# A decoder layer's expert pass: which engine subtracts v's low parts, and where the last tile is routed

## The chip, the cores and the metric

The kernel runs on one core of one Trainium2 chip. The metric is the time of one execution on the device in microseconds, the median of several runs.

## What is computed

One decoder layer on 512 tokens of width 1024: attention of two kinds, an output projection, and then a feed-forward part in which each token picks 128 of 16384 single-neuron experts (8 heads, the best 16 pairs of two keys each). The attention part is not touched here. The expert part is:

```python
def chunk(args):
    hx, e, g = args                       # tokens, their 128 experts, their gates
    act = jax.nn.gelu(jnp.einsum('cd,ced->ce', hx, u[e]), approximate=False)
    return jnp.einsum('ce,ced->cd', g * act, v[e])
```

where `e` and `g` come from top-16 searches over two sets of 128 key scores for each head and a top-16 search over the 256 sums of the winners.

## The kernel before

The 512 tokens are four tiles of 128. Three of them (384 tokens, `DT`) are computed densely: the activation of all 16384 experts on TensorE, multiplied by a gate matrix that is zero where a token did not pick the expert. The fourth tile (`GT`) is computed by fetching: for each of its 128 slots (`SLOTS`) GpSimd fetches one row of u, later of v, per token by an indirect DMA, and VectorE takes the row dots (`dot`) and accumulates (`accumulate`).

`experts` is the pass over u, 128 tiles of 128 experts. TensorE multiplies tile `i` with the 384 tokens, ScalarE applies gelu, SyncE stores the result and loads later tiles. Up to tile 63 (`WHOLE`) TensorE works on raw float32; from 64 on each tile is split in a high part (ScalarE, `u_hi`) and a low part (VectorE, `rest`), three products each, and TensorE waits for `lo_ok`. In the same pass the gate matrix is built for the three dense token tiles, one after the other, in stretches of 40 tiles that begin at `TURN_AT` = 18, 68, 111 (the third is shorter): for most tiles of a stretch VectorE makes one-hot matrices (`hots`), TensorE multiplies them (`gates`) and ScalarE evicts them. Behind the last eviction of the first stretch, in tile 57, ScalarE issues two stores of 4 MB each of the finished gates (line 1435), and its queue stands until they are accepted. Tiles without gates in a stretch are every fifth (73, 78 and so on).

VectorE's order in this pass is written out by hand (lines 1543 to 1566): for tile `i` first `hots`, then `rest`, then routing steps, then dots, and `slots` where a stretch begins. How many routing steps and dots are done by tile `i` is read from piecewise linear tables, `STEPS_AT` and `DOTS_AT`, by `due`. A token tile is routed in 8 heads of 4 steps; behind the 32nd step comes `pick` (15 instructions on 128x2048 elements and less), which makes the indices. Each dot frees one of 7 row buffers and so lets GpSimd fetch the next row (line 1379, waits for `dot_ok`).

`combine` is the pass over v, again 128 tiles, two buffers (`c` = tile modulo 2). For tile `j`: SyncE loads v, the activations and the gates (`load`, released by `vlo_ok` and `wa_ok`); ScalarE makes `v_hi` once TensorE is through with tile `j-2`, then `wa_hi`; VectorE makes `wa` (the product of activations and gates, lines 1748 and 1749) and `wa_lo` (line 1759); `v_lo` is made by VectorE for even tiles (line 1755) and by GpSimd for odd ones (line 1699); TensorE (`tile`, line 1806) waits for `v_lo` and `wa_lo` and does 18 matmuls. Behind each tile VectorE accumulates one fetched row (line 1770). GpSimd's queue holds, for each odd tile, the subtraction and behind it two fetches (line 1690), three rows ahead in a ring of 5. In the middle of the pass SyncE also loads the three other rows of x2 and the final gain (lines 1673, 1674).

Of the kernel before, what the change touches and what calls it, by code (L numbers as in the profile page):

```python
# [26 lines left out]
F32 = mybir.dt.float32  # L27
# [4 lines left out]
ALU = mybir.AluOpType  # L32
# [5 lines left out]
S = 512  # L38
QT = S // P
KD = D // P  # L40
# [27 lines left out]
PH = 8  # L68
GT = QT - 1
DT = GT * P  # L70
SLOTS = PH * TOPK
# [1063 lines left out]
def peer_scores(nc, io, m, psum):  # L1135

    with ExitStack() as ctx:
# [81 lines left out]
        def _(pe):  # L1219
# [22 lines left out]
N_TILES = NKEYS  # L1242
ROUNDS = N_TILES // 2
# [6 lines left out]
V_RING = 5  # L1250
ORDER = (0, 2, 1)
WHOLE = 64
TURN_AT = (18, 68, 111)
STRETCH = 40
RESTS = (5, 10)
TAIL_QUADS = 2
EARLY_DOTS = 6
DOTS_AT = ((TURN_AT[0], EARLY_DOTS), (TURN_AT[0] + STRETCH, 76), (TURN_AT[1], 94), (TURN_AT[1] + STRETCH - 2, SLOTS))
STEPS_AT = (((TURN_AT[0], 0), (TURN_AT[0] + STRETCH - 4, PH * 4)),
            ((TURN_AT[0] + STRETCH, 0), (TURN_AT[1], 16), (TURN_AT[1] + STRETCH - 6, PH * 4)))  # L1260


def chunk_at(ch):
# [17 lines left out]
def due(points, i):  # L1281

    if i <= points[0][0]:
        return points[0][1]
    for (a, x), (b, y) in zip(points, points[1:]):
        if i <= b:
            return x + -(-(y - x) * (i - a) // (b - a))
    return points[-1][1]
# [17 lines left out]
def experts(nc, io, m, psum):  # L1306

    with ExitStack() as ctx:
# [130 lines left out]
        def _(dve):  # L1439
# [4 lines left out]
            def pick(part):  # L1444

                cpos = m.cpos[:, :, :].rearrange("p h k -> p (h k)")
                cols = slice(part * SLOTS, (part + 1) * SLOTS)
                dve.tensor_scalar(m.rc[:, 0, :], cpos, 4, None, ALU.logical_shift_right)
                dve.tensor_copy(m.wheref[:, :, :, :], m.where[:, :, :, :])
                link(dve.tensor_scalar(m.rc[:, 1, :], cpos, 15, None, ALU.bitwise_and))  # L1450
                link(dve.tensor_copy(m.rcf[:, :, :], m.rc[:, :, :]))
                for c in range(2):
                    link(dve.tensor_tensor(m.pick[:, :, :], m.rcf[:, c, :].unsqueeze(2).to_broadcast([P, SLOTS, TOPK]),
                                           m.iota[:, :].unsqueeze(1).to_broadcast([P, SLOTS, TOPK]), ALU.is_equal))
                    p4 = m.pick[:, :, :].rearrange("p (h k) a -> p h k a", h=PH)
                    link(dve.tensor_tensor(p4, p4, m.wheref[:, c].unsqueeze(2).to_broadcast([P, PH, TOPK, TOPK]),
                                           ALU.mult))
                    link(dve.tensor_reduce(m.routed[:, c, cols], m.pick[:, :, :], X, ALU.add))
                dve.tensor_tensor(m.routed[:, 2, cols].rearrange("p (h k) -> p h k", h=PH), m.ctop[:, :, :],
                                  m.ctop[:, :, 0:1].to_broadcast([P, PH, TOPK]), ALU.subtract).then_inc(routed_ok, 1)  # L1460
# [82 lines left out]
            for i in range(TURN_AT[0], N_TILES):  # L1543
# [12 lines left out]
                for ch in range(2):  # L1556
                    while step[ch] < due(STEPS_AT[ch], i):
                        route(dve, chain, m, ORDER[ch + 1], step[ch] // ROUTE_STEPS, step[ch] % ROUTE_STEPS)
                        step[ch] += 1
                        if step[ch] == PH * ROUTE_STEPS:  # L1560
                            pick(1)
                while s < due(DOTS_AT, i):
                    dot(s)
# [54 lines left out]
def combine(nc, io, m, psum):  # L1618

    with ExitStack() as ctx:  # L1620
        sb = m.scratch().take

        def sem(name):
            return ctx.enter_context(nc.semaphore(name))

        hi = sb("v_hi", [P, 2, D], F32R)
        lo = sb("v_lo", [P, 2, D], F32R)
# [5 lines left out]
        raw = sb("v_raw", [P, 2, D])  # L1633
# [8 lines left out]
        vhi_ok, wa_ok, wahi_ok, walo_ok, o_mm = (  # L1642
            sem("vhi_ok"), sem("wa_ok"), sem("wahi_ok"), sem("walo_ok"), sem("o2_mm"))
        vlo_ok = [sem("vlo_ok0"), sem("vlo_ok1")]
        vg_in = [sem(f"vg_in{k}") for k in range(V_RING)]
        acc_ok = sem("acc_ok")
        t_mm, f_add, f_sq, f_var, f_std, f_rs, f_ok, f_out = (
            sem("tile_mm"), sem("f_add"), sem("f_sq"), sem("f_var"), sem("f_std"), sem("f_rs"), sem("f_ok"), sem("f_out"))
# [34 lines left out]
        @block.gpsimd  # L1683
        def _(pool):
            def gather(s):

                k = s % V_RING
                if s >= V_RING:
                    pool.wait_ge(acc_ok, s - V_RING + 1)
                pool.indirect_dma_start(out=v_rows[k][:, :], out_offset=None, in_=io.v,  # L1690
                                        in_offset=bass.IndirectOffsetOnAxis(ap=m.eid[:, s:s + 1], axis=0)
                                        ).then_inc(vg_in[k], 16)

            ahead = V_RING - 2
            for j in range(N_TILES):
                if j % 2 == 1:
                    pool.wait_ge(vhi_ok, j + 1)
                    src = m.v_first[:, 1, :, DT:S] if j == 1 else raw[:, 1, :].rearrange("p (k n) -> p k n", k=KD)
                    pool.tensor_tensor(lo[:, 1, :].rearrange("p (k n) -> p k n", k=KD), src,  # L1699
                                       hi[:, 1, :].bitcast(F32).rearrange("p (k n) -> p k n", k=KD), ALU.subtract  # L1700
                                       ).then_inc(vlo_ok[1], 1)
                if j == 1:
                    pool.wait_ge(vlo_ok[1], 1)
                    for c in range(2):
                        pool.wait_ge(m.a_out[c], 16 * ROUNDS)
                    for s in range(ahead + 1):
                        gather(s)
                if 1 <= j < SLOTS - ahead:
                    gather(j + ahead)

        @block.scalar
        def _(act):
# [27 lines left out]
        @block.vector  # L1740
        def _(dve):
            def weigh(j):
                c = j % 2
                dve.wait_ge(ag_in[c], 32 * (j // 2) + 32)
                if j >= 2:
                    dve.wait_ge(walo_ok, j - 1)
                    dve.wait_ge(wahi_ok, j - 1)
                dve.tensor_tensor(wa[:, c, 0:CHUNK], acts[:, c, 0:CHUNK], gates[:, c, :], ALU.mult)  # L1748
                dve.tensor_tensor(wa[:, c, CHUNK:DT].rearrange("p (o t) -> p o t", o=2),  # L1749
                                  acts[:, c, CHUNK:DT].rearrange("p (o t) -> p o t", o=2), m.dense[:, :, j, :],  # L1750
                                  ALU.mult).then_inc(wa_ok, 1)
                if c == 0:
                    dve.wait_ge(vhi_ok, j + 1)
                    src = m.v_first[:, 0, :, DT:S] if j == 0 else raw[:, 0, :].rearrange("p (k n) -> p k n", k=KD)
                    dve.tensor_tensor(lo[:, 0, :].rearrange("p (k n) -> p k n", k=KD), src,  # L1755
                                      hi[:, 0, :].bitcast(F32).rearrange("p (k n) -> p k n", k=KD), ALU.subtract
                                      ).then_inc(vlo_ok[0], 1)
                dve.wait_ge(wahi_ok, j + 1)
                dve.tensor_tensor(wa_lo[:, c, :], wa[:, c, :], wa_hi[:, c, :].bitcast(F32), ALU.subtract  # L1759
                                  ).then_inc(walo_ok, 1)  # L1760

            def accumulate(s):

                k = s % V_RING
                dve.wait_ge(vg_in[k], 16 * (s // V_RING) + 16)
                if s:
                    dve.wait_ge(acc_ok, s)
                else:
                    dve.wait_ge(x2_in, 16)
                return dve.scalar_tensor_tensor(out=x2[:, GT, :], in0=v_rows[k][:, :], scalar=m.coef[:, s:s + 1],  # L1770
                                                in1=x2[:, GT, :], op0=ALU.mult, op1=ALU.add)

            for j in range(N_TILES):
                weigh(j)
                ins = accumulate(j).then_inc(acc_ok if j < SLOTS - 1 else f_add, 1)
            dve.wait_ge(rest_in, 32)

            def add(t):

                dve.wait_ge(t_mm, t + 1)  # L1780
                xt = x2[:, t, :].rearrange("p (b n) -> p b n", b=2)
                dve.tensor_tensor(xt, psum[:, 2 * t:2 * t + 2, :], xt, ALU.add).then_inc(f_add, 1)  # L1782

            for i, t in enumerate(order):
                if i + 1 < QT:
                    add(order[i + 1])
                dve.wait_ge(f_sq, i + 1)
                dve.tensor_scalar(stat[:, 1, t:t + 1], stat[:, 0, t:t + 1], 1.0 / D, EPS, ALU.mult, ALU.add
                                  ).then_inc(f_var, 1)
                dve.wait_ge(f_std, i + 1)  # L1790
                dve.reciprocal(stat[:, 3, t:t + 1], stat[:, 2, t:t + 1]).then_inc(f_rs, 1)
                dve.wait_ge(f_rs, i + 1)
                dve.scalar_tensor_tensor(out=x2[:, t, :], in0=x2[:, t, :], scalar=stat[:, 3, t:t + 1], in1=fg[:, :],  # L1793
                                         op0=ALU.mult, op1=ALU.mult).then_inc(f_ok, 1)
# [284 lines left out]
```

## Time and profile before

| | us |
|---|---|
| median of 3 runs | 1981.46 |
| lowest and highest | 1968.76, 1995.77 |
| profiled execution, its own time | 1936.32 |
| its span, first to last instruction | 1934.1 |
| TensorE busy | 1783.6 (92%) |
| VectorE busy | 1379.6 (71%) |
| ScalarE busy | 634.6 (33%) |
| GpSimd busy | 484.5 (25%) |
| first product of a tile in the pass over v, alone, median (line 1748, 128x128) | 0.293 |
| second product, alone, median (line 1749, 128x256) | 0.414 |
| accumulation, mean (line 1770, 128x1024) | 1.279 |

The page gives busy times, the chain of work that ended last and the costliest groups; the trace gives every instruction with its start, duration, and, in brackets, how long the engine had stood idle before it and what released it. Matmuls are pipelined, so distances between starts tell more than durations. "issue" as a releaser means that the profile shows none.

### The profile page before, as it was taken

What the parts mean: (1) busy time and instruction counts of PE and PEld (TensorE: products, weight loads), DVE (VectorE), ACT (ScalarE), POOL (GpSimd) and SP (SyncE); (2) the same over time, 40 slices, a digit from 0 to 9 for tenths busy, and PEclk for the clock granted to TensorE, in tenths of its full rate; (3) what the DMA queues carried; (4) which work ended last, traced back from release to release, by engine and by line L of the source; (5) the groups of instructions that cost most, each with busy time, mean ns of one, the idle gap of its engine ahead of it and who ended that gap; (6) DMA issues with size and microseconds to landing.
All of it is one profiled execution on the core that took longest, in us unless ns stands there. A gap on an engine that the chain in (4) does not pass through costs nothing. (4 is left out here: it accounts for less than half of the span.)

```text
span 1934.1 us, 26535 instructions
## 1 busy us (share of the span) xinstructions
PE 1783.6 (92%) x8905; PEld 1386.8 (72%) x8905; DVE 1379.6 (71%) x3293; ACT 634.6 (33%) x998; POOL 484.5 (25%) x369
## 2 busy tenths in 40 slices
PE   7999999987998999999679997998999998999997
PEld 6876676676885566665369997897777776777775
DVE  2445456545678968788568888486788887888887
ACT  3433343342221022222024443454333332333333
POOL 0100000011001034343321110001454554455552
PEclk9986999989999999999899998998999999999999
DMA  6520000022224589887987783445778888888885
GB/s 222 197 77 23 1 1 1 1 80 87 87 65 150 158 265 306 301 275 239 355 272 224 240 247 121 131 129 190 279 283 288 303 287 301 287 305 293 302 286 213
DMA packets 215116, 380.76 MB, mean 197 GB/s; under 512 B 16707, under 2 KB 148099, under 8 KB 214892
## 3 DMA queue, kind: packets, MB, share of 16 engines
q1 hardware_dynamic: 159840, 226.40, 35.7%
q0 software_dynamic: 37952, 143.18, 20.9%
q10 hardware_dynamic: 17228, 9.98, 1.7%
q8 instruction: 51, 0.84, 0.2%
q14 instruction: 45, 0.37, 0.1%
HBM read 340.66 MB, written 41.98 MB: 198 GB/s over the span
## 5 line engine op out<-in xcount | busy, mean ns | idle before, releaser
L1806 PE MATMUL psum<-v_hi,wa_hi 128*128 128x512 f32 x768 | 309.1, 403 | 42.0 <-DVE wa_lo L1759 32.8
L1806 PE MATMUL psum<-v_lo,wa_hi 128*128 128x512 f32 x768 | 301.6, 393 | 0.0
L1806 PE MATMUL psum<-v_hi,wa_lo 128*128 128x512 f32 x768 | 301.0, 392 | 0.0
L1379 POOL DMA_INDIRECT u_rows<-u,eid x128 | 155.8, 1217 | 404.9 <-DVE sdot L1501 368.9
L1699 POOL TENSOR_TENSOR v_lo<-v_raw,v_hi 128x1024 fp32r<-128x1024 f32 x63 | 161.4, 2562 | 255.9 <-ACT v_hi L1721 255.9
L1806 PEld LDWEIGHTS psum<-v_hi,wa_hi 128*128 128x128 f32 x768 | 145.4, 189 | 97.7 <-DVE wa_lo L1759 36.0
L1721 ACT ACTIVATE v_hi<-v_raw 128x1024 fp32r<-128x1024 f32 x126 | 133.5, 1059 | 247.8 <-PE psum L1806 204.4
L103 PE MATMUL psum<-h_hi,u_hi 128*128 128x384 f32 x512 | 180.8, 353 | 29.4 <-DVE u_lo L1507 29.4
L1584 PE MATMUL psum<-h_raw,u_raw 128*128 128x384 f32 x512 | 174.5, 498 | 24.6 <-ACT act_out L1395 17.4
L1759 DVE TENSOR_TENSOR wa_lo<-wa,wa_hi 128x384 fp32r<-128x384 f32 x128 | 151.0, 1180 | 42.8 <-ACT wa_hi L1723 37.5
L103 PE MATMUL psum<-h_lo,u_hi 128*128 128x384 f32 x512 | 175.9, 344 | 0.0
L103 PE MATMUL psum<-h_hi,u_lo 128*128 128x384 f32 x512 | 175.8, 343 | 0.0
L1584 PE MATMUL psum<-h_raw,v_first 128*128 128x384 f32 x512 | 171.8, 492 | 0.0
L1770 DVE SCALAR_TENSOR_TENSOR x_back<-v_rows,sdot,x_back 128x1024 f32<-128x1024 f32 x128 | 163.7, 1279 | 8.7 <-DMA v_rows<-v,eid 8.7
L1806 PEld LDWEIGHTS psum<-v_hi,wa_lo 128*128 128x128 f32 x768 | 145.5, 190 | 31.6
L1806 PEld LDWEIGHTS psum<-v_lo,wa_hi 128*128 128x128 f32 x768 | 145.7, 190 | 28.5
L1584 PEld LDWEIGHTS psum<-h_raw,u_raw 128*128 128x128 f32 x512 | 98.1, 195 | 90.7 <-issue 29.3
L1395 ACT ACTIVATE act_out<-psum 128x384 f32<-128x384 f32 x128 | 61.6, 482 | 303.3 <-PE psum L1584 267.5
L1501 DVE CUSTOM_DVE_ANT_0 u_rows<-u_rows,h_tok 128x1024 f32<-128x1024 f32 x128 | 153.0, 1221 | 2.3
L1584 PEld LDWEIGHTS psum<-h_raw,v_first 128*128 128x128 f32 x512 | 96.7, 192 | 64.3 <-issue 1.7
L1690 POOL DMA_INDIRECT v_rows<-v,eid x128 | 129.9, 1015 | 30.8 <-issue 22.3
L103 PEld LDWEIGHTS psum<-h_hi,u_hi 128*128 128x128 f32 x512 | 99.4, 194 | 31.6 <-DVE u_lo L1507 31.6
(288 smaller groups left out, 3130.4 us busy)
## 6 DMA issues: line engine op xcount, KB each, us to landing
v_raw<-v SPq DMA_DIRECT2D x126, 512.0 KB
u_raw<-uT SPq DMA_DIRECT2D x66, 512.0 KB
v_first<-uT SPq DMA_DIRECT2D x62, 512.0 KB
acts<-act_out SPq DMA_DIRECT2D x128, 192.0 KB
acts_in<-acts SPq DMA_DIRECT2D x128, 192.0 KB, 3.6
wq_raw<-wq SPq DMA_DIRECT2D x16, 512.0 KB, 3.6
gates<-dense ACTq DMA_DIRECT2D x2, 4096.0 KB, 38.5
gates_in<-gates SPq DMA_DIRECT2D x128, 64.0 KB, 4.6
```

Of the source, the lines that this page charges most:

```text
L103: mm = pe.matmul(bank, w[:, k, :], x[:, k, :], start=(i == 0), stop=(i == n - 1))
L1379: pool.indirect_dma_start(out=m.u_rows[:, k, :], out_offset=None, in_=io.u, in_offset=bass.IndirectOffsetOnAxis(ap=m.eid[:, s:s + 1], axis ...
L1395: act.activation(act_out[:, c, :], psum[:, c, 0:DT], ACT.Gelu).then_inc(a_ok, 1)
L1501: dve.tensor_tensor_reduce(m.u_rows[:, k, :], m.u_rows[:, k, :], m.h_tok[:, :], 1.0, 0.0, ALU.mult, ALU.add, m.sdot[:, s:s + 1]).then_inc( ...
L1584: mm = pe.matmul(psum[:, c, 0:DT], raw(i)[:, k, :], m.h_raw[:, k, :], start=(k == 0), stop=(k == KD - 1))
L1690: pool.indirect_dma_start(out=v_rows[k][:, :], out_offset=None, in_=io.v, in_offset=bass.IndirectOffsetOnAxis(ap=m.eid[:, s:s + 1], axis=0 ...
L1699: pool.tensor_tensor(lo[:, 1, :].rearrange("p (k n) -> p k n", k=KD), src, hi[:, 1, :].bitcast(F32).rearrange("p (k n) -> p k n", k=KD), A ...
L1721: act.activation(hi[:, c, :], raw[:, c, :], ACT.Copy).then_inc(vhi_ok, 1)
L1759: dve.tensor_tensor(wa_lo[:, c, :], wa[:, c, :], wa_hi[:, c, :].bitcast(F32), ALU.subtract).then_inc(walo_ok, 1)
L1770: return dve.scalar_tensor_tensor(out=x2[:, GT, :], in0=v_rows[k][:, :], scalar=m.coef[:, s:s + 1], in1=x2[:, GT, :], op0=ALU.mult, op1=AL ...
L1806: mm = pe.matmul(psum[:, 2 * t + b, :], w[:, c, ts], v[:, c, bs], start=(first and n == 0), stop=(last and n == 2), skip_group_check=True)
```

## The change

In `experts` the two tables change: dots reach 78 instead of 76 by tile 58, then 80 instead of 94 by tile 68, and 128 by tile 106 as before. Routing of the last token tile goes from step 0 at tile 58 straight to step 32 at tile 74, where before it reached step 16 at tile 68 and step 32 by tile 102. In `combine` VectorE makes `v_lo` of every tile; GpSimd's queue holds only the fetches, each released by the accumulation that frees its buffer; and VectorE accumulates row `j-1` behind tile `j`, with the last row behind the loop.

```diff
-DOTS_AT = ((TURN_AT[0], EARLY_DOTS), (TURN_AT[0] + STRETCH, 76), (TURN_AT[1], 94), (TURN_AT[1] + STRETCH - 2, SLOTS))
+DOTS_AT = ((TURN_AT[0], EARLY_DOTS), (TURN_AT[0] + STRETCH, 78), (TURN_AT[1], 80), (TURN_AT[1] + STRETCH - 2, SLOTS))
 STEPS_AT = (((TURN_AT[0], 0), (TURN_AT[0] + STRETCH - 4, PH * 4)),
-            ((TURN_AT[0] + STRETCH, 0), (TURN_AT[1], 16), (TURN_AT[1] + STRETCH - 6, PH * 4)))
+            ((TURN_AT[0] + STRETCH, 0), (TURN_AT[1] + 6, PH * 4)))
...
-            ahead = V_RING - 2
-            for j in range(N_TILES):
-                if j % 2 == 1:
-                    pool.wait_ge(vhi_ok, j + 1)
-                    src = m.v_first[:, 1, :, DT:S] if j == 1 else raw[:, 1, :].rearrange("p (k n) -> p k n", k=KD)
-                    pool.tensor_tensor(lo[:, 1, :].rearrange("p (k n) -> p k n", k=KD), src,
-                                       hi[:, 1, :].bitcast(F32).rearrange("p (k n) -> p k n", k=KD), ALU.subtract
-                                       ).then_inc(vlo_ok[1], 1)
-                if j == 1:
-                    pool.wait_ge(vlo_ok[1], 1)
-                    for c in range(2):
-                        pool.wait_ge(m.a_out[c], 16 * ROUNDS)
-                    for s in range(ahead + 1):
-                        gather(s)
-                if 1 <= j < SLOTS - ahead:
-                    gather(j + ahead)
+            for c in range(2):
+                pool.wait_ge(vlo_ok[c], 1)
+                pool.wait_ge(m.a_out[c], 16 * ROUNDS)
+            for s in range(SLOTS):
+                gather(s)
...
-                if c == 0:
-                    dve.wait_ge(vhi_ok, j + 1)
-                    src = m.v_first[:, 0, :, DT:S] if j == 0 else raw[:, 0, :].rearrange("p (k n) -> p k n", k=KD)
-                    dve.tensor_tensor(lo[:, 0, :].rearrange("p (k n) -> p k n", k=KD), src,
-                                      hi[:, 0, :].bitcast(F32).rearrange("p (k n) -> p k n", k=KD), ALU.subtract
-                                      ).then_inc(vlo_ok[0], 1)
+                dve.wait_ge(vhi_ok, j + 1)
+                src = m.v_first[:, c, :, DT:S] if j < 2 else raw[:, c, :].rearrange("p (k n) -> p k n", k=KD)
+                dve.tensor_tensor(lo[:, c, :].rearrange("p (k n) -> p k n", k=KD), src,
+                                  hi[:, c, :].bitcast(F32).rearrange("p (k n) -> p k n", k=KD), ALU.subtract
+                                  ).then_inc(vlo_ok[c], 1)
...
             for j in range(N_TILES):
                 weigh(j)
-                ins = accumulate(j).then_inc(acc_ok if j < SLOTS - 1 else f_add, 1)
+                if j:
+                    accumulate(j - 1).then_inc(acc_ok, 1)
+            accumulate(SLOTS - 1).then_inc(f_add, 1)
```

## Rows read from the trace of the kernel before

**Rows 1.** Busy time by stretch, us: PE, PEld, DVE, ACT, POOL, clock, DMA share, GB/s
```profile
597.00:1337.40 740.40, 685.23 (x3721) 532.88 (x3721) 586.86 (x1676) 233.26 (x302) 156.63 (x130) 0.96 0.71 228
1337.40:1922.10 584.70, 547.11 (x2304) 431.41 (x2304) 476.31 (x575) 200.29 (x258) 293.51 (x192) 0.99 0.81 289
```

**Rows 2.** Timeline, pass over v, tiles 34 to 36: start, duration, instruction, idle before
```profile
1496.60 1.21 DVE L1755 TENSOR_TENSOR v_lo<-v_raw,v_hi 128x1024 fp32r<-128x1024 f32 x1
1497.74 0.55 DVE L1759 TENSOR_TENSOR wa_lo<-wa,wa_hi 128x384 fp32r<-128x384 f32 x1
...
1499.20 0.39 PE L1806 MATMUL psum<-v_hi,wa_hi 128*128 128x512 f32 x1
...
1499.46 1.06 ACT L1721 ACTIVATE v_hi<-v_raw 128x1024 fp32r<-128x1024 f32 x1 [2.21 <-PE psum L1806]
...
1500.60 2.59 POOL L1699 TENSOR_TENSOR v_lo<-v_raw,v_hi 128x1024 fp32r<-128x1024 f32 x1 [3.63 <-ACT v_hi L1721]
...
1501.49 2.12 DVE L1759 TENSOR_TENSOR wa_lo<-wa,wa_hi 128x384 fp32r<-128x384 f32 x1 [0.59 <-ACT wa_hi L1723]
...
1503.66 0.50 PE L1806 MATMUL psum<-v_hi,wa_hi 128*128 128x512 f32 x1 [0.22 <-issue]
...
1507.87 0.39 PE L1806 MATMUL psum<-v_hi,wa_hi 128*128 128x512 f32 x1
```

**Rows 3.** Timeline, pass over v: VectorE at its start, TensorE in its middle
```profile
1346.07 1.28 DVE L1770 SCALAR_TENSOR_TENSOR x_back<-v_rows,sdot,x_back 128x1024 f32<-128x1024 f32 x1 [8.74 <-DMA v_rows<-v,eid]
...
1639.09 0.79 PE L1806 MATMUL psum<-v_hi,wa_hi 128*128 128x512 f32 x1 [5.72 <-DVE wa_lo L1759]
```

**Rows 4.** Waits in the pass over v: us in total, times, longest
```profile
ACT v_hi L1721 <- DMA v_raw<-v: 43.0, 19, 5.8
```

**Rows 5.** Timeline of TensorE, pass over u: tiles 60, 64, 68 to 71, 101
```profile
955.77 10.69 PE L1584 MATMUL psum<-h_raw,u_raw 128*128 128x384 f32 x26 [17.41 <-ACT act_out L1395]
...
981.12 0.45 PE L103 MATMUL psum<-h_hi,u_hi 128*128 128x384 f32 x1 [2.41 <-DVE u_lo L1507]
...
1005.29 0.44 PE L103 MATMUL psum<-h_hi,u_hi 128*128 128x384 f32 x1 [1.41 <-DVE u_lo L1507]
...
1009.57 0.49 PE L1595 MATMUL psum<-eye,routed 128*128 128x128 f32 x3
1015.48 0.69 PE L103 MATMUL psum<-h_hi,u_hi 128*128 128x384 f32 x1 [5.42 <-DVE u_lo L1507]
...
1023.10 0.42 PE L103 MATMUL psum<-h_hi,u_hi 128*128 128x384 f32 x1
...
1028.02 0.42 PE L103 MATMUL psum<-h_hi,u_hi 128*128 128x384 f32 x1
...
1183.92 0.69 PE L103 MATMUL psum<-h_hi,u_hi 128*128 128x384 f32 x1 [12.67 <-DVE u_lo L1507]
```

**Rows 6.** Timeline of ScalarE's queue at the store of the gates
```profile
929.09 25.94 ACTq L1435 DMA_DIRECT2D gates<-dense  x2
```

**Rows 7.** DMA queues, 929 to 943 us, then 943 to 955 us: packets, MB, share
```profile
q0 software_dynamic: 857, 3.12, 58.1%
q10 hardware_dynamic: 2761, 1.41, 33.3%
q1 hardware_dynamic: 295, 0.75, 14.3%
...
q10 hardware_dynamic: 5229, 2.67, 73.5%
q0 software_dynamic: 499, 1.78, 36.3%
```

**Rows 8.** Timeline of VectorE, pass over u: two steps, then pick, dot, hots, rest
```profile
921.82 0.29 DVE L1111 MAX8 best<-ps_late 128x8 f32<-128x128 f32 x1
...
924.69 1.23 DVE L1501 CUSTOM_DVE_ANT_0 u_rows<-u_rows,h_tok 128x1024 f32<-128x1024 f32 x1
...
1164.75 0.22 DVE L1448 TENSOR_SCALAR rc<-cpos 128x128 uint32<-128x128 uint32 x1
...
1179.83 1.22 DVE L1501 CUSTOM_DVE_ANT_0 u_rows<-u_rows,h_tok 128x1024 f32<-128x1024 f32 x1
...
1182.65 1.22 DVE L1507 TENSOR_TENSOR u_lo<-u_raw,u_hi 128x1024 fp32r<-128x1024 f32 x1
```

## The prediction

> **What bounds the kernel now.** I read the busy times by stretch first, then the gaps in front of TensorE in time order, then, for each kind of gap, what the releasing engine was doing, and last the DMA rows.
>
> The two passes take 740.4 and 584.7 us of the span, and TensorE is busy for 685.2 and 547.1 of them [rows 1]. So TensorE is the bound, and what can be won lies in its idle time, about 55 us in the pass over u and 38 us in the pass over v, and in nothing that another engine merely does faster.
>
> In the pass over v look at one pair of tiles [rows 2]. Tile 34 starts at 1499.20, tile 35 at 1503.66, tile 36 at 1507.87: the odd tile comes 4.46 us after the even one, the next even one only 4.21 us after it. The rows between show why. TensorE has finished tile 33 when ScalarE begins v_hi at 1499.46 (1.06 us). GpSimd then takes 2.59 us for v_lo. VectorE's wa_lo starts inside that time and takes 2.12 us, where the one before, with GpSimd quiet, took 0.55 us. It ends together with the start of tile 35. So every odd tile is released by the chain v_hi, v_lo on GpSimd, wa_lo held up, and an even tile is not.
>
> In the pass over u four gaps carry the argument [rows 5]: 17.41 us ahead of tile 60 (TensorE wants act_out, and ScalarE stands in its queue for 25.94 us at the store of the gates [rows 6]), some 34.4 us for the five tiles 64 to 68 (981.12 to 1015.48) where 4.28 us each would be 21.4, with a last gap of 5.42 us at the first gates of the second stretch, and 12.67 us at tile 101, where VectorE runs the whole of pick in one piece [rows 8].
>
> **The pass over v, part by part.** Removed: 64 GpSimd subtractions of 2.59 us. Added: 64 on VectorE at 1.21 us [rows 2]. VectorE's work for a tile is then 0.29 + 0.42 for the two products (their unhindered times, from the table of the profile), 1.21, 0.55 and 1.28 us, together 3.75 us, below the 4.21 us of TensorE, so VectorE doesn't become the bound. The chain behind the end of the tile two before is v_hi 1.06, v_lo 1.21, wa_lo 0.55 and about 0.4 us of handovers: 3.2 us, where TensorE needs 4.21 us for the tile between. The odd tile is no longer waited for, with 1.0 us to spare. All 128 tiles should then come at the pitch of the even ones: 128 x 4.21 = 538.9 us.
>
> What has to be added to that. The first tile after a long stop is slow: 7.62 us where its neighbour takes 4.92 [rows 5], 2.7 us. At the start VectorE now does the whole of tile 1 before it waits for the first fetched row, which before held it for 8.74 us until 1346.07 [rows 3]; two slow tiles from 1337.4 end about 1348, the row comes about 1345.5 and VectorE needs 1.28 + 0.7 + 1.21 + 0.55 us for tile 2, so about 1 us is left of that wait. In the middle the load of x2 and of the final gain stands in SyncE's queue ahead of v's next tile and stops TensorE for 5.72 us [rows 3]. That load stays; v_lo of odd tiles being 1.4 us faster, and the margin of 1.0 us behind it, take it down to about 3.0, and again 2.7 us for the slow tile. Sum 538.9 + 2.7 + 1.0 + 3.0 + 2.7 = 548.3, against 584.7: 36.4 us gained. The last accumulation moves behind tile 127, two of them (2.6 us) instead of one; but wa_lo of that tile is now ready 1 us before TensorE wants it, so I take the tail at nothing, and at 1.3 us if that lead is missing.
>
> The fetches. GpSimd issues the same 128, and one no longer stands behind an arithmetic instruction. The new order lets a fetch go as soon as a buffer is free, so it leads its use by four to five tiles instead of three to four; rows come no later than now. What is new is the demand: 289 GB/s at a share of 0.81 over 584.7 us [rows 1] becomes 289 x 584.7 / 548.3 = 308 GB/s at 0.86. Of this stage's loads ScalarE has already waited for v_raw 43.0 us, 19 times, 5.8 us at most [rows 4]. These loads are released by v_lo and gain 1.2 us on odd tiles, which pays for the shorter pitch. I take nothing for it, and as its bound the rival below.
>
> **The pass over u.** The work is the same, 128 dots, 64 steps and a pick for each token tile; only their places move. Costs: a dot 1.14, hots 1.68 (together 2.82, from 1179.83 to 1182.65), rest 1.14, two steps 2.87 (921.82 to 924.69), pick 15.08 us (1164.75 to 1179.83) [rows 8].
>
> Between the stretches, tiles 59 to 63, before has 9 dots and after has 1. Each dot lets GpSimd fetch a row, and the rows compete with the store of the gates. The store's packets went through at 2761 / (14 x 0.333) = 592 per us of their own share in the first stretch and at 5229 / (12 x 0.735) = 593 in the second [rows 7]. ScalarE came free after these 7990 packets, 13.5 us of their own time; the rest of 25.9 us were others. Of the others SyncE's loads stay (0.143 x 14 = 2.0 us), and of 857 + 499 packets of rows those that were asked for before the store stay, about 1.4 rows of some 6 per 8.1 us, 1.9 us. So ScalarE comes free after 17.4 instead of 25.9 us: 8.5 us off the gap of 17.41. The bound below is nothing (the store limited by itself), above 12.
>
> Tiles 64 to 68: rest and two steps are 4.0 us a tile, under TensorE's 4.28 (1005.29 to 1009.57). One dot at tile 64 makes 5.1 us to tile 65, then 4 x 4.28, then the 5.9 us from 1009.57 to 1015.48, which stay: 28.1 against 34.4, 6.3 us gained.
>
> Tiles 69 to 75: with gates VectorE has 1.68 + 1.14 + 2.87 and one or two dots, 6.8 or 8.0 us where TensorE needs 4.92 (1023.10 to 1028.02). After the start of tile 69 tile 70 comes at 8.0, 71 at 14.8, 72 at 21.7, 73 (no gates) at 28.0, 74 at 34.8, and then pick runs in tile 74: tile 75 at 34.8 + 2.87 + 15.08 + 1.14 + 1.68 + 1.14 = 56.7. Before this takes 7.62 + 3 x 4.92 + 4.28 + 4.92 = 31.6 us. Lost 25.1. After tile 75 VectorE has 1.68 + 1.14 + 1.26 x 1.14 = 4.3 us a tile, under 4.92, and tile 101 loses its 12.67 us: net 12.4 lost. Slow tiles after the long stops are two in either kernel.
>
> The pass over u: -8.5 - 6.3 + 12.4 = -2.4 us. Two large moves nearly cancel.
>
> **The sum.** 36.4 + 2.4 = 38.8 us off 1936.32 us, the profiled execution's own time (its span is 1934.1), gives 1897.5. The runs shown have a median of 1981.46, 45 us more than the profiled one; nothing in the profile says where these lie, so I carry the difference and not the ratio: 1981.46 - 38.8 = 1942.7 us.
>
> **What a page says of the exclusive access.** On wa_lo the row shows 2.12 us while GpSimd subtracts and 0.55 without [rows 2]. The Trainium skill, SBUF — State Buffer, section "Who interferes with whom", has it that a VectorE instruction with two inputs in SBUF and a GpSimd instruction that reads SBUF exclude each other for the whole instruction. It adds that writing descriptors for a fetch is not held up by such a VectorE instruction. By the first the trace agrees; by the second GpSimd's remaining work is safe beside a busier VectorE, which is what speaks against the rival on the slow side.
>
> **The rivals.** *DMA becomes the bound of the pass over v* (0.18). For: 308 GB/s asked, 43.0 us of waits for v_raw now. Against: the share is only 0.81. If the pass can't go above 298 GB/s, 3% over now, it takes 584.7 x 289 / 298 = 567 us, 18 us gained, with the pass over u 20: 1961 us. *The store doesn't come free earlier* (0.14). For: its packets are small and could be limited by themselves. Then the pass over u loses 6.1 us, and the whole gains 30: 1951 us. *The change of v_lo does nothing* (0.05): VectorE's in-order queue puts wa, v_lo, wa_lo behind v_hi, and a late landing of the gates would hold all three; then only the pass over u is left, within 2 to 6 us of now: 1979 to 1988 us. *Slower: VectorE waits for fetched rows* (0.03). Accumulation stands in order ahead of the next tile's products. If a fetch took GpSimd longer than a tile's 4.21 us, because VectorE is now busy nearly all the time, each tile would take as long as a fetch; at 4.9 us the pass is 627 us, 42 slower: 2021 us. Now GpSimd is busy 293.5 us in the pass [rows 1] and the 64 subtractions are 166 of them, so a fetch takes 1.0 us, and it would have to grow fourfold. The forecast itself has 0.60.
>
> **How the numbers follow.** Faster by over 2% (about what a measurement of this kernel can tell from no change) means below 1941.8 us, more than 39.6 us gained. The forecast lies at 38.8, on the edge. Its own range is 1922 to 1955: up by a store that frees at 12 us and middle and start stops that vanish (3.5 + 7.7 us more, and some tenths per tile where a tile follows without any gap), down by a third of the gain in pitch, 12 us. A little over half of 0.60 (0.34), and 0.08 of the spread of the first two rivals, is below the edge: 0.42 faster. Slower by over 2% are the slow rival, 0.03, and 0.02 of the case in which v_lo does nothing and tile 75's stall is larger than computed: 0.05. The rest, 0.53, is within 2%. Range 1922 to 1966, which takes in the first two rivals and leaves out the last two.
>
> **What would show it.** In the pass over v: wa_lo at 0.55 us everywhere, the odd tile 4.2 us behind the even one, the pass 548 us long, v_lo on GpSimd gone. In the pass over u: ScalarE's 25.9 us at the store become 17, tile 69 starts 28 us after tile 64, a gap of 17 us at tile 75 in place of 12.7 at tile 101. It is wrong if ScalarE's waits for v_raw grow far over 43 us, or if the gap at the store stays 17 us.

## The result and the profile after

| | before | after |
|---|---|---|
| median of the comparison, us | 1952.90 (10 runs) | 1911.05 (10 runs) |
| lowest and highest | 1927.52, 1995.77 | 1881.76, 1932.25 |
| profiled execution, its own time | 1936.32 | 1917.94 |
| its span | 1934.1 | 1916.1 |

The ratio is 0.9792, 95% interval 0.9721 to 0.9863: the kernel is faster, and whether by 2% or less the interval leaves open. Predicted were 1942.7 us, 1922 to 1966; the median lies 11 us below the lower end. One thing has to be known to read these times: executions of either kernel spread over 50 to 70 us, the long ones are those with a low mean granted clock of TensorE (before, measured again beside the experiments: 1928 to 1936 us at 0.956 to 0.961, 1968 to 1981 at 0.938 to 0.930; after: 1882 to 1883 us at 0.961 to 0.962, 1931 to 1932 at 0.932 to 0.933), and a ratio is formed without the long ones, while a median is over all.

**Where the profiled executions differ.** I cut both spans at the first product of the pass over u and at the first matmul of the pass over v.

| us | up to the pass over u | pass over u | pass over v, to the end | span |
|---|---|---|---|---|
| before | 596.7 | 740.7 | 596.6 | 1934.1 |
| after | 632.6 | 735.1 | 548.3 | 1916.1 |
| difference | +35.9 | -5.6 | -48.3 | -18.0 |

The two passes gained 53.9 us, and 35.9 of them don't show in this span, because the part ahead of the change, whose code is the same, was longer. Busy time by stretch in that part, kernel before (columns as in [rows 1]):

```profile
0.00:200.00 200.00, 183.25 (x904) 144.00 (x904) 85.55 (x202) 70.11 (x125) 8.05 (x21) 0.86 0.37 125
200.00:300.00 100.00, 99.75 (x585) 69.14 (x585) 54.06 (x214) 36.49 (x110) 4.79 (x6) 1.00 0.00 1
300.00:596.70 296.70, 267.68 (x1394) 209.11 (x1393) 168.77 (x617) 90.65 (x196) 21.24 (x22) 0.96 0.16 52
```

And the changed kernel:

```profile
0.00:200.00 200.00, 182.68 (x890) 142.16 (x891) 85.19 (x201) 68.80 (x122) 8.02 (x21) 0.86 0.37 125
200.00:300.00 100.00, 100.00 (x381) 65.01 (x381) 32.84 (x129) 24.73 (x73) 0.00 (x0) 0.64 0.00 1
300.00:632.60 332.60, 303.31 (x1613) 235.78 (x1613) 191.18 (x701) 104.30 (x236) 26.02 (x28) 0.96 0.15 47
```

The first 200 us agree to 14 matmuls. From 200 to 300 us TensorE is busy throughout in both, but at a mean of 0.64 of full speed it gets 381 matmuls through instead of 585. The mean hides two levels. From 200 to 270 us the changed kernel runs at 0.50, 1.2 GHz, and from 280 us at 1.00, 2.4 GHz:

```profile
200.00:270.00 70.00, 70.00 (x215) 44.44 (x215) 18.94 (x74) 14.36 (x43) 0.00 (x0) 0.50 0.00 1
```

Both executions fell to the lower level between 170 and 180 us, where TensorE was busy for 8.1 of 10 us (27 and 29 matmuls); the kernel before was back at 1.00 by 200 us. In the passes themselves the clock is nearly the same in both, 0.97 and 0.99 against 0.96 and 0.99 in [rows 1], so these can be compared directly. The two passes of the changed kernel (the second row ends with the start of the last matmul, as in [rows 1]):

```profile
632.60:1367.70 735.10, 684.99 (x3721) 532.76 (x3721) 587.05 (x1677) 233.36 (x302) 157.71 (x129) 0.97 0.72 230
1367.70:1903.50 535.80, 526.67 (x2304) 434.77 (x2304) 443.14 (x638) 196.96 (x256) 130.94 (x128) 0.99 0.92 315
```

Against [rows 1] the matmuls of the pass over v take 535.8 instead of 584.7 us. TensorE is busy for all but 9 us of them, where it stood for 38. The work behind them grew from 12.0 to 12.6 us.

**The pass over v, tiles 32 to 34.** Timeline of the changed kernel; the rows that answer to [rows 2]:

```profile
1499.73 0.94 POOL L1690 DMA_INDIRECT v_rows<-v,eid  x1 [3.21 <-DVE x_back L1758]
...
1500.58 1.23 DVE L1743 TENSOR_TENSOR v_lo<-v_raw,v_hi 128x1024 fp32r<-128x1024 f32 x1
...
1501.72 0.55 DVE L1747 TENSOR_TENSOR wa_lo<-wa,wa_hi 128x384 fp32r<-128x384 f32 x1
...
1503.37 0.39 PE L1796 MATMUL psum<-v_hi,wa_hi 128*128 128x512 f32 x1
...
1507.45 0.39 PE L1796 MATMUL psum<-v_hi,wa_hi 128*128 128x512 f32 x1
...
1511.53 0.39 PE L1796 MATMUL psum<-v_hi,wa_hi 128*128 128x512 f32 x1
```

wa_lo takes 0.55 us and ends 1.1 us before TensorE wants it. Both pitches are 4.08 us, not 4.21. The difference is in the first matmuls of a tile: the first takes 0.39 us here and 0.50 us for the odd tile in [rows 2], which TensorE had waited for. The tile that starts after a stop is itself 0.13 us longer, and the prediction had read its pitch off just such a tile.

Timeline of TensorE in the changed kernel, tiles 2, 3 and 64, 65, the stops that remain:

```profile
1380.33 0.50 PE L1796 MATMUL psum<-v_hi,wa_hi 128*128 128x512 f32 x1 [2.53 <-DVE wa_lo L1747]
...
1384.55 0.39 PE L1796 MATMUL psum<-v_hi,wa_hi 128*128 128x512 f32 x1
...
1640.46 0.79 PE L1796 MATMUL psum<-v_hi,wa_hi 128*128 128x512 f32 x1 [6.32 <-DVE wa_lo L1747]
...
1646.66 0.39 PE L1796 MATMUL psum<-v_hi,wa_hi 128*128 128x512 f32 x1
```

Tile 2 shows the same thing inside this kernel: it waited, its first matmul took 0.50, and tile 3 comes 4.22 us later. The middle stop is 6.32 us, where it was 5.72 [rows 3]: it didn't shrink. Behind it tile 64 takes 6.20 us, and its row shows why it is slow: the granted clock is 0.65 of full speed.

```profile
1640.46:1646.66 6.20, 6.20 (x18) 4.96 (x19) 5.02 (x8) 0.52 (x1) 3.76 (x2) 0.65 0.71 224
```

Waits in the pass over v, with the row that answers to [rows 4]:

```profile
DVE wa L1737 <- DMA gates_in<-gates: 62.2, 92, 7.5
ACT v_hi L1710 <- DMA v_raw<-v: 59.4, 21, 7.9
...
PE psum L1796 <- DVE wa_lo L1747: 13.5, 4, 6.3
```

ScalarE waits longer for v (59.4 us against 43.0), at a DMA share of 0.92. Yet TensorE waits for wa_lo only four times, 13.5 us in all.

**The pass over u.** The rows of the changed kernel that answer to [rows 6] and [rows 5]: the store in ScalarE's queue, then TensorE at tiles 60, 64, 69 and 75.

```profile
962.40 17.05 ACTq L1435 DMA_DIRECT2D gates<-dense  x2
```
```profile
980.19 13.42 PE L1584 MATMUL psum<-h_raw,u_raw 128*128 128x384 f32 x32 [8.56 <-ACT act_out L1395]
1006.41 0.68 PE L103 MATMUL psum<-h_hi,u_hi 128*128 128x384 f32 x1 [2.48 <-DVE u_lo L1507]
...
1034.90 0.69 PE L103 MATMUL psum<-h_hi,u_hi 128*128 128x384 f32 x1 [5.42 <-DVE u_lo L1507]
...
1091.75 0.69 PE L103 MATMUL psum<-h_hi,u_hi 128*128 128x384 f32 x1 [15.22 <-DVE u_lo L1507]
```

The store holds ScalarE 17.05 instead of 25.94 us, and the gap behind it is 8.56 instead of 17.41. Tile 69 comes 28.49 us after tile 64, tile 75 comes 56.85 us after tile 69, with a gap of 15.22 us ahead of it. The gap at tile 101 is gone.

### The profile page after: what moved, and what is told of

Same layout as the page of the kernel before. It is cut to its first block and busy times, and to the rows that moved or that the text cites. A ratio compares the mean times of both kernels' runs of the same rounds, so it can differ in the third digit from the quotient of the medians.

```text
span 1916.1 us, 26537 instructions
## 1 busy us (share of the span) xinstructions
PE 1798.0 (94%) x8905; PEld 1410.5 (74%) x8905; DVE 1347.7 (70%) x3357; ACT 632.2 (33%) x998; POOL 322.7 (17%) x305
## 5 line engine op out<-in xcount | busy, mean ns | idle before, releaser
L1796 PE MATMUL psum<-v_hi,wa_hi 128*128 128x512 f32 x768 | 300.8, 392 | 13.5 <-DVE wa_lo L1747 13.5
L1743 DVE TENSOR_TENSOR v_lo<-v_raw,v_hi 128x1024 fp32r<-128x1024 f32 x126 | 154.1, 1223 | 21.2 <-ACT v_hi L1710 19.5
L809 ACT ACTIVATE pr<-sc,top 128x128 f32<-128x128 f32 (+1 forms) x96 | 53.9, 562 | 163.6 <-DVE top L899 128.4
```

What stands on the lines that cost most here:

```text
L809: act.activation(pr[:, s % RING, 0:w], sc[:, s % RING, 0:w], ACT.Exp, bias=top[:, s, 0:1], scale=-1.0, accum_out=sums[:, s, 0:1]).then_inc ...
L1743: dve.tensor_tensor(lo[:, c, :].rearrange("p (k n) -> p k n", k=KD), src, hi[:, c, :].bitcast(F32).rearrange("p (k n) -> p k n", k=KD), AL ...
L1796: mm = pe.matmul(psum[:, 2 * t + b, :], w[:, c, ts], v[:, c, bs], start=(first and n == 0), stop=(last and n == 2), skip_group_check=True)
```

## The experiments

All lengths of a pass are cut as in the table above, from the profiled execution; medians stand beside the median of the kernel before on the same chip. Where no ratio stands, the runs gave no interval. The medians are of 4 to 10 executions that spread as above (e7's profiled one took 1874.45 us), so the readings go by the lengths of the passes. How far those can be trusted, one code shows: the changed kernel, e2, e3 and e7 have the same pass over u and take 735.1, 735.3, 734.8 and 734.6 us, but the kernel before and e1, also with one and the same pass over u, take 740.7 and 737.9.

| us | pass over u | pass over v | median, before | ratio, 95% interval |
|---|---|---|---|---|
| e1 combine alone | 737.9 | 549.1 | 1906.58, 1935.11 | |
| e2 tables alone | 735.3 | 596.8 | 1931.55, 1935.11 | 1.0011 (0.9978 to 1.0045) |
| e3 GpSimd makes v_lo again | 734.8 | 591.5 | 1931.49, 1935.11 | 0.9990 (0.9943 to 1.0036) |
| e4 old places of the steps | 724.2 | 553.7 | 1879.83, 1935.11 | 0.9710 (0.9612 to 0.9808) |
| e5 31 steps by tile 63 | 723.8 | 551.5 | 1882.63, 1934.11 | 0.9701 (0.9629 to 0.9773) |
| e6 and pick in parts | 710.1 | 549.0 | 1874.58, 1934.11 | |
| e7 x2 in parts | 734.6 | 543.5 | 1902.06, 1934.11 | |
| e8 store in eight parts | 724.3 | 548.5 | 1872.35, 1934.11 | 0.9679 (0.9623 to 0.9736) |
| e10 halves apart | 724.1 | 548.2 | 1871.85, 1935.54 | 0.9667 (0.9590 to 0.9745) |
| e9 all edits | 710.5 | 546.9 | 1872.43, 1935.54 | 0.9565 (0.9466 to 0.9664) |
| e11 all, 24 steps early | 697.5 | 543.9 | 1848.68, 1947.64 | 0.9519 (0.9465 to 0.9572) |

### The two halves of the change

e1 is the changed kernel with the two tables of before (below), e2 the kernel before with the two new tables.

```diff
 # e1
+DOTS_AT = ((TURN_AT[0], EARLY_DOTS), (TURN_AT[0] + STRETCH, 76), (TURN_AT[1], 94), (TURN_AT[1] + STRETCH - 2, SLOTS))
+            ((TURN_AT[0] + STRETCH, 0), (TURN_AT[1], 16), (TURN_AT[1] + STRETCH - 6, PH * 4)))
```

> The kernel before with only the edits of combine. Theory: the gain sits in the pass over v, because the chain v_hi, v_lo on GpSimd, wa_lo held up released every odd tile. Then the pass over v (first matmul to the end of the span, 596.6 us before, 548.3 after) comes out at 548 to 550 us, tiles 4.08 us apart, and the pass over u stays at 740.7 us. The whole is 46 to 49 us below before. Rival: the two edits help each other (the pass over v is short only because the pass over u leaves other things behind): 560 us or more for the pass over v.

> The kernel before with only the two tables. Theory: two large moves nearly cancel in the pass over u: gap at the store of the gates 8.6 us instead of 17.4, tiles 64 to 68 in 28.5 us instead of 34.4, tiles 69 to 74 in 57 instead of 31.5, gap at tile 101 gone. The pass over u is 735 us (740.7 before), the pass over v unchanged at 596.6 us to the end of the span; the whole 3 to 7 us below before, inside the noise of the clock. Rival: the tables alone make it slower, by 6 us or more, since VectorE's overload weighs more without the rest.

The gap at the store (timeline of TensorE) in e1, then in e2, and in e2 the one at tile 75:

```profile
955.77 13.09 PE L1584 MATMUL psum<-h_raw,u_raw 128*128 128x384 f32 x32 [16.54 <-ACT act_out L1395]
```
```profile
944.29 8.15 PE L1584 MATMUL psum<-h_raw,u_raw 128*128 128x384 f32 x15 [8.26 <-ACT act_out L1395]
...
1056.06 0.69 PE L103 MATMUL psum<-h_hi,u_hi 128*128 128x384 f32 x1 [16.82 <-DVE u_lo L1507]
```

The halves add up: 737.9 and 549.1 in the one, 735.3 and 596.8 in the other. Nearly the whole gain is the pass over v. The tables are worth 3 to 5 us in the pass over u, which is little more than the 2.8 us between the kernel before and e1, and by e2's interval nothing that shows in the time.

What each table is worth alone needs the next experiments. That the places of the dots set the time of the store is seen in all traces: with the old ones it holds ScalarE for 25.94 us (before) and 25.05 (e1), with the new ones, in the seven kernels that keep the two halves together, for 16.52 to 17.97.

### VectorE's subtraction, or the order of the queues

e3 keeps the new tables and the later accumulation, but gives v_lo of odd tiles back to GpSimd, with the fetches paced as before.

```diff
+                if j % 2 == 1:
+                    pool.wait_ge(vhi_ok, j + 1)
+                    src = m.v_first[:, 1, :, DT:S] if j == 1 else raw[:, 1, :].rearrange("p (k n) -> p k n", k=KD)
+                    pool.tensor_tensor(lo[:, 1, :].rearrange("p (k n) -> p k n", k=KD), src,
+                                       hi[:, 1, :].bitcast(F32).rearrange("p (k n) -> p k n", k=KD), ALU.subtract
+                                       ).then_inc(vlo_ok[1], 1)
...
```

> The changed kernel, but GpSimd subtracts v_lo of the odd tiles again and paces the fetches as before; only the accumulation stays one tile later. Theory (the exclusive access and the 2.5 us on GpSimd): odd tiles stay 4.3 to 4.5 us behind even ones and wa_lo of odd tiles 2.1 to 2.5 us, only the wait at the start (5 to 6 us) is gained; pass over v to the end of the span 585 to 592 us. Rival (the order of accumulation and the freer fetches made the gain): 548 to 555 us and tiles 4.1 us apart.

Waits of VectorE and TensorE around the start (timeline of e3, first VectorE, then TensorE), and the busy times of its pass:

```profile
1340.33 1.28 DVE L1770 SCALAR_TENSOR_TENSOR x_back<-v_rows,sdot,x_back 128x1024 f32<-128x1024 f32 x1 [5.86 <-DMA v_rows<-v,eid]
```
```profile
1343.81 0.50 PE L1808 MATMUL psum<-v_hi,wa_hi 128*128 128x512 f32 x1 [2.99 <-DVE wa_lo L1759]
```
```profile
1330.70:1922.30 591.60, 548.02 (x2304) 431.69 (x2304) 482.97 (x587) 204.35 (x266) 301.94 (x192) 0.98 0.80 289
```

The pass takes 591.5 us. Against e2's 596.8 the order alone gives 5.3 us; against the changed kernel's 548.3 the subtraction gives 43.2. In these 43.2 us the fetches are also freed from their places behind the subtractions, but VectorE waits for a fetched row only once in e3, the 5.86 us above (7.1 us in the changed kernel), so that is no rival. With the subtraction on GpSimd the even-to-odd pitch is 4.5 us again, and the odd-to-even one 4.22.

### The pass over u: steps and pick

e4 is the changed kernel with the old places of the routing steps. e5 puts 31 of them before tile 64 and the last at tile 100; e6 puts all 32 before tile 64 and cuts pick into seven parts (the short operations ahead, then its six large ones, the last with what follows it), one every four tiles from tile 72.

```diff
 # e4
+            ((TURN_AT[0] + STRETCH, 0), (TURN_AT[1], 16), (TURN_AT[1] + STRETCH - 6, PH * 4)))
 # e5
+            ((TURN_AT[0] + STRETCH, 0), (WHOLE - 1, PH * 4 - 1), (TURN_AT[1] + 31, PH * 4 - 1), (TURN_AT[1] + 32, PH * 4)))
 # e6
+            ((TURN_AT[0] + STRETCH, 0), (WHOLE - 1, PH * 4)))
+PICK_AT = tuple(range(TURN_AT[1] + 4, TURN_AT[1] + 32, 4))
+                if i in PICK_AT:
+                    pick_parts(1)[PICK_AT.index(i)]()
```

> The changed kernel with the routing steps of the last tile where they were before; only the dots keep their new places. Theory: the gain in the pass over u is that row fetches no longer run beside the store of the gates, and the loss is that two steps for each tile and then pick overload VectorE in tiles 69 to 74. Then the gap at the store stays 8.6 us, tiles 64 to 68 take 28 us, tiles 69 to 74 some 32 to 36 us, and pick costs 12.7 to 15 us near tile 100. Pass over u 722 to 728 us, against 735 after. Rival (store gap set by the routing steps or by the store alone, dots dearer in the stretch of gates): 735 to 745 us.

> The changed kernel, but 31 of the 32 routing steps of the last tile are done by tile 63, in the time in which VectorE waited, and the 32nd step and the pick at tile 100. If the 25 us that tiles 69 to 75 lost to eleven routing steps are all that was wrong with the new places, tiles 69 to 75 take 31.4 us as with the old places of the steps, the gap of the pick (13 to 15 us) comes at tile 101, and the pass over u falls from 735.1 us to 720 to 724 us. Rival: VectorE has no free time before tile 64 (it is the row dots that use it); then the steps push tiles 60 to 64 and the pass over u stays at 730 us or more.

> As the run before, but all 32 steps by tile 63 and the pick of the last tile cut into seven parts of 2.2 to 3 us, one every four tiles from tile 72 to 96. If the pick stops TensorE only because its 15 us stand in one piece, the gap of 12.7 to 15 us is gone and no gap over 1 us takes its place between tiles 69 and 110: the pass over u at 706 to 711 us. Rival: VectorE is so full between tiles 69 and 104 that the parts come back as slow tiles: 718 us or more.

Timeline of TensorE, the gap of pick in e4, then in e5:

```profile
1172.47 0.69 PE L103 MATMUL psum<-h_hi,u_hi 128*128 128x384 f32 x1 [13.85 <-DVE u_lo L1507]
```
```profile
1210.18 0.69 PE L103 MATMUL psum<-h_hi,u_hi 128*128 128x384 f32 x1 [12.91 <-DVE u_lo L1507]
```

In both, tile 75 comes 31.4 us after tile 69 instead of 56.85, and pick's gap is back at tile 101: 724.2 and 723.8 us. So the new places of the dots gained what was forecast (16.5 us against 8.5 + 6.3), and the new places of the steps gave most of it back. In e6 TensorE has no gap over 1 us between tiles 70 and 110, although the same work is done there: 710.1 us. Pick cost its gap only because it stood in one piece.

### The middle stop of the pass over v

```diff
-            sp.dma_start(x2[:, 0:GT, :], x2_dram[:, 0:GT, :]).then_inc(rest_in, 16)
-            sp.dma_start(fg[:, :], io.final_g.partition_broadcast(P)).then_inc(rest_in, 16)
+            parts = [(t, b) for t in range(GT) for b in range(4)] + [(GT, b) for b in range(4)]
+            every = 3
...
+            for n, (t, b) in enumerate(parts):
+                cs = slice(b * (D // 4), (b + 1) * (D // 4))
+                if t < GT:
+                    sp.dma_start(x2[:, t, cs], x2_dram[:, t, cs]).then_inc(rest_in, 16)
+                else:
+                    sp.dma_start(fg[:, cs], io.final_g[cs].partition_broadcast(P)).then_inc(rest_in, 16)
+                with sp.Fori(4 + every * n, 4 + every * (n + 1)) as r:
+                    for c in range(2):
+                        load(r, c)
```

> The changed kernel, but the 2 MB that SyncE loads between the two halves of the pass over v (the residual of three tiles and the final gain) are cut into 16 loads of 128 KB, one every six tiles. If the stop at tile 64 (6.3 us, then a tile 2.1 us longer) is the weight tile queued behind the 2 MB, it is gone, and the pass over v takes 539 to 541 us instead of 548.3. Rival: the DMA engines (0.92 busy) are the bound, and the 2 MB cost their 6 to 7 us wherever they stand: 546 to 549 us, with many tiles above 4.08 us.

Timeline of TensorE in e7, tiles 63 to 65, then 80 and 92, and the busy times of the pass:

```profile
1591.46 0.39 PE L1805 MATMUL psum<-v_hi,wa_hi 128*128 128x512 f32 x1
...
1595.54 0.39 PE L1805 MATMUL psum<-v_hi,wa_hi 128*128 128x512 f32 x1
...
1599.62 0.39 PE L1805 MATMUL psum<-v_hi,wa_hi 128*128 128x512 f32 x1
...
1662.13 0.50 PE L1805 MATMUL psum<-v_hi,wa_hi 128*128 128x512 f32 x1 [1.16 <-DVE wa_lo L1756]
...
1713.17 0.50 PE L1805 MATMUL psum<-v_hi,wa_hi 128*128 128x512 f32 x1 [1.78 <-DVE wa_lo L1756]
```
```profile
1329.10:1872.60 543.50, 525.33 (x2304) 433.20 (x2304) 452.44 (x651) 199.37 (x266) 132.04 (x128) 0.99 0.91 315
```

The stop at tile 64 is gone, 8.6 us of it with its slow tile, and two small ones have come, 3.6 us together with the slower tiles behind them, at tiles 80 and 92, which is where the first and the third part of the gain stand in SyncE's queue. 543.5 us misses the 539 to 541 expected. It is below the rival's 546 to 549: the 2 MB don't cost their time wherever they stand.

### What the store costs

e8 issues it in eight parts, one a tile from tile 59; e10 keeps the two halves and sets them four tiles apart.

```diff
 # e10
+                if i in (TURN_AT[0] + STRETCH + 1, TURN_AT[0] + STRETCH + 5):
+                    b = int(i > TURN_AT[0] + STRETCH + 1)
+                    act.wait_ge(w_ok, QUADS)
+                    act.dma_start(io.gates[b * half:(b + 1) * half, :, :].rearrange("a b t -> b a t"),
+                                  m.dense[:, chunk_at(0), b * half:(b + 1) * half, :]).then_inc(w_out, 16)
```

> The changed kernel, but the store of the gates by ScalarE, two transfers issued in 17.05 us in one piece, is cut into eight, one a tile from tile 59 to 66. If TensorE's gap of 8.56 us at tile 60 is the activation of tile 59 waiting behind the issue, the gap is gone or under 1 us, each part is issued in about 2.1 us, and the pass over u takes 726 to 728 us instead of 735.1. Rival: the parts take more than a tile's slack each, or the tiles from 64 on, where ScalarE has more to do, slow down: 732 us or more.

> The changed kernel, but the two transfers of the store, 4 MB each, stand at tiles 59 and 63 of ScalarE instead of behind each other at tile 58. In eight parts each issue took 0.38 us, so the 17.05 us are not the work of issuing. If the issue of the second transfer waits until the first has drained, each of the two set apart by four tiles (some 20 us) is issued in under 1 us or at most a few us, TensorE's gap of 8.56 us is gone, and the pass over u takes 724 to 727 us. Rival: the wait hangs on the size of one transfer; then each takes about 8.5 us and both activations behind them come late: two gaps of up to 4 us, pass over u 732 us or more.

ScalarE's queue in e8, the second and third of its parts, and in e10, both halves:

```profile
940.04 0.39 ACTq L1426 DMA_DIRECT2D gates<-dense  x1
945.21 0.38 ACTq L1426 DMA_DIRECT2D gates<-dense  x1
```
```profile
935.30 0.41 ACTq L1425 DMA_DIRECT2D gates<-dense  x1
955.94 0.39 ACTq L1425 DMA_DIRECT2D gates<-dense  x1
```

Two transfers of the same size take 0.41 and 0.39 us when they stand 20.6 us apart, and 17.05 us together when they stand behind each other. So the time is neither the issuing nor the size: the second waits while the first drains. The 2.1 us expected for each part of e8 were wrong for the same reason: they are 0.38 to 0.45. (A half is 8192 pieces of 512 bytes, and ScalarE had come free after the 7990 packets counted in [rows 7].) The gap at tile 60 is gone in both, and the pass over u gains 10.8 and 11.0 us, some 2 more than the gap alone. They lie in the stretch behind the gap, here in e10:

```profile
935.09 10.48 PE L1584 MATMUL psum<-h_raw,u_raw 128*128 128x384 f32 x32
```

The 32 matmuls of tiles 60 to 63 take 10.48 us, where the changed kernel needed 13.42 behind its stop, at a granted clock of 0.78 instead of 1.00. Of these 2.9 us some are lost again at tile 68, 0.9 in e8 and 0.6 in e10.

### All of it together

e9 has the edits of e6, e7 and e8; e11 is the same with 24 steps before tile 64, eight after tile 68, and pick's parts at tiles 85 to 109.

```diff
+            ((TURN_AT[0] + STRETCH, 0), (WHOLE - 1, 24), (TURN_AT[1], 24), (84, PH * 4)))
+PICK_AT = tuple(range(85, 110, 4))
```

> The changed kernel with the three edits of the last runs together: all steps of the last tile by tile 63 and the pick in seven parts, the store in eight parts, the 2 MB of the pass over v in 16 loads. If the gains add up, the pass over u takes 735.1 - 25.0 - 10.8 = 699.3 us and the pass over v 543.5 us, 94.5 us less than before in the two together, and the ratio to the kernel before is 0.951. Rival: the steps of the last tile were free before tile 64 only because TensorE stood still there for 8 us behind the store; without that stop they push tiles 60 to 64, and the pass over u takes 704 us or more.

> The kernel with all edits again, but 24 routing steps of the last tile by tile 63 instead of 32, the other 8 between tiles 69 and 84, and the seven parts of the pick at tiles 85 to 109. With 32 steps TensorE stood 13.87 us at tile 64, against 2.5 us where the steps were few; the excess of 11.4 us is eight steps of 1.43 us. If VectorE's room before tile 64 is 24 steps and its room after tile 69 takes the other eight, the gap at tile 64 falls to 2.5 us, no gap over 1 us comes between tiles 70 and 110, and the pass over u takes 699 to 702 us (710.5 with 32 steps), the ratio to the kernel before 0.951. Rival: VectorE is full after tile 69 and the eight steps come back there as slow tiles: 706 us or more.

Tile 64 in e9 and in e11 (timeline of TensorE):

```profile
974.51 0.69 PE L103 MATMUL psum<-h_hi,u_hi 128*128 128x384 f32 x1 [13.87 <-DVE u_lo L1526]
```
```profile
1011.24 0.45 PE L103 MATMUL psum<-h_hi,u_hi 128*128 128x384 f32 x1 [2.40 <-DVE u_lo L1526]
```

In e9 the rival held: 710.5 us, no better than e6's 710.1 without the new store. The steps before tile 64 had been free only behind the stop at the store; VectorE is now late by 13.87 us at tile 64, so the stop moved four tiles on. The pass over v takes 546.9 us; e7's stop of 1.78 us at tile 92 is 1.29 here, and two of 2.0 us have come at tiles 8 and 112, which I have not traced. Eight steps fewer before tile 64 take the gap to 2.40 us, and the eight make one tile after tile 69 0.4 us longer: 697.5 us, below the 699 to 702 expected, with 543.9 for the pass over v. e11 is the fastest kernel of this study, ratio 0.9519 to the kernel before.

## Why the prediction was right and wrong

**What failed is the base of the sum.** The prediction says: "nothing in the profile says where these lie, so I carry the difference and not the ratio: 1981.46 - 38.8 = 1942.7 us". Those 45 us between the median of three runs and the profiled one are no property of the kernel. They go with how the clock was granted. No long execution of the kernel before left a trace, but of the 13 profiled executions three are long: the changed kernel, e5 and e11, at a mean of 0.942, 0.937 and 0.938. In these three the part ahead of the passes, whose code is the same in all, takes 632.6, 639.7 and 649.4 us, and 594 to 601 in the other ten; and each of the three has one stretch of about 100 us at the lower level there, with TensorE busy (in e5 it gets 311 matmuls through from 300 to 400 us, at 0.52). Ten runs of the kernel before have their median at 1952.9; from there the sum gives 1914.1, 3 us above the measured 1911.05. With the profiled execution's own time as base it gives 1897.5, 0.7% below it. Three runs within 27 us of each other, all 32 us or more above the profiled one, were the sign that the two came from different conditions; the range took in none of that.

**The case that came is the forecast one.** The difference of the medians is 41.9 us and 0.9792 of 1952.9 is 40.6 less, where 38.8 were predicted. In the passes of the two profiled executions it is 53.9, so the terms were too small by 15. (1936.32 - 53.9 is 1882.4, and the shortest executions took 1881.8 to 1882.8.) That 38.8 lies so near 41.9 is partly luck: the medians mix executions at different clocks.

**The pass over v: mechanism right, one term mis-sized.** "128 x 4.21 = 538.9" should read 128 x 4.08 = 522.2, 16.7 us too many. The 4.21 came from a tile that TensorE had started after a wait, and that wait was to be removed. The start was put at 2.7 + 1.0 and measured 1.7 (tile 0 at 5.79) + 2.7 (tile 1 at 6.78), 0.7 more. The middle was put at 3.0 + 2.7 = 5.7 and measured 8.6 (10.56 + 6.20 less two tiles): its 6.32 us of waiting did not shrink. That the shorter pitch wants SyncE's next tile sooner is my reading of it and was not tried alone. Together 16.7 - 0.7 - 2.9 = 13.1, against 12.5 between 548.3 and 535.8; the rest is in a few tiles near the start that take 4.2 to 4.5 us. The tail was put at nothing, or at 1.3 us, and grew by 0.6.

**The pass over u: the terms held, one of them by luck.** Store 17.4 expected, 17.05 measured, and its gap 8.9 and 8.56; tiles 64 to 69 28.1 and 28.49; tiles 69 to 75 56.7 and 56.85; 12.67 at tile 101 gone. The sum was -2.4, measured -5.6. Of these 3.2 us some 2.1 lie ahead of tile 64, where the gap before the gates of tile 54, 3.98 us before and 2.89 after, is 1.1, and 1.9 behind tile 75: the prediction counted two slow tiles after the long stops in either kernel, but tile 101 takes 4.92 instead of 7.10 us and tile 112 7.18 instead of 8.26, while tile 75 takes only 1.6 more. The other two stretches came 0.4 and 0.3 us worse than forecast. Within tiles 64 to 68 two errors cancel: tile 65 came 5.85 us after tile 64 and not 5.1, and each of the next three 4.16 after the one before and not 4.28, another pitch read behind a wait. What the prediction had for the store's cause, other packets ahead in the engines, gave the right size, but it missed what e10 shows, that the two halves need not hold ScalarE at all.

**The rivals.** DMA as the bound of the pass over v fell: 315 GB/s at 0.92 were moved, above the 298 it assumed, and e7 moves the same with the stop spread out. "The store doesn't come free earlier" fell by 17.05 us. "The change of v_lo does nothing" fell by e3. VectorE waited for fetched rows once, 7.1 us at the start, and GpSimd's fetches took 130.94 us in all, 1.0 us each, as the last one had it.

## What to carry to other kernels

Make the sum against one execution and its own time, and when the runs shown lie well off it, ask first at which clock they ran; let the range cover both. Read the pitch of a stage that will no longer wait from a tile that didn't wait, not from one behind a stop. Work placed "where the engine is idle" is free only as long as the stop that made it idle stays; when that stop is removed, recount the room.

## What the runs showed of the hardware

- A tile's first matmul after a wait takes 0.50 us instead of 0.39, and the tile 4.22 instead of 4.08 us. After a longer stop, 6.32 us, the tile takes 6.20, at a granted clock of 0.65.
- A transfer of 4 MB in 512-byte pieces is issued in 0.41 us when its queue is empty. Two behind each other hold the issuing engine 17.05 us, and 25.94 us with more row fetches beside them; eight of 1 MB, 4 to 8.5 us apart, 0.38 to 0.45 us each.
- VectorE's wa_lo takes 0.55 us in every tile once GpSimd only fetches; its v_lo takes 1.23 us, against 1.21 before, and a fetch 0.94.
- The same code at the same place of the program was granted 1.00 in one execution and a mean of 0.64 in another over 100 us, 70 of them at 0.50, with TensorE busy for all of them. Three of 13 profiled executions have such a stretch, and their part ahead of the passes is 31 to 55 us longer than in the others. What decides it was not tried.
